# Summing the squares of a norm on VectorE, with one product with ones per block, in three norms of a two-layer backbone

**Trace summary.** One profiled execution on the slowest core, in us unless ns is written; L12 is line 12 of the kernel. 1 busy time (PEld: TensorE's weight loads), 2 busy tenths in 40 slices (PEclk: granted clock), 3 DMA queues, 4 the chain that ended last, 5 costly groups with the idle time before them and its releaser, 6 DMA issues.

```text
span 1350.7 us, 21924 instructions; the slowest of 8 cores (1336.2 to 1350.7 us)
## 1 busy us (share of the span) xinstructions
PE 1230.8 (91%) x7290; PEld 609.9 (45%) x7418; DVE 529.7 (39%) x946; ACT 581.2 (43%) x1070; POOL 146.2 (11%) x265
## 2 busy tenths in 40 slices
PE   2478989999999999999978999998999999999995
PEld 1153435444444445555544554563344444444442
DVE  0477770822210084220174341564666632117203
ACT  2386566631112275112367755664545314234121
POOL 1100600001100101100100000112111000101100
PEclk9789979999999999999989999999999999999997
DMA  8985863367866736754644553555747344847991
GB/s 199 201 176 156 139 165 64 65 105 136 148 112 112 121 63 109 142 106 86 106 109 110 116 129 70 96 94 91 131 78 119 52 75 83 142 91 116 170 229 63
DMA packets 48971, 157.86 MB, mean 117 GB/s; under 512 B 5953, under 2 KB 12129, under 8 KB 48610
## 3 DMA queue, kind: packets, MB, share of 16 engines
q0 software_dynamic: 34752, 124.17, 54.3%
q1 hardware_dynamic: 14114, 32.28, 7.2%
HBM read 265.91 MB, written 14.68 MB: 208 GB/s over the span
## 4 chain that ended last, share of the span: by engine, by line
PE 75%; DVE 7%; issue 6%; DMA 6%; ACT 4%; SPq 0%; DVEq 0%; POOL 0%; ACTq 0%; another core or an unknown queue 0%; POOLq 0%
PE ps L453 33%; PE ps L492 18%; PE ps L517 7%; PE ps L635 5%; DVE tn L1320 3%; DMA Xp<-xT_p 2%; DMA w<-adaW 2%; PE ps L652 2%; PE ps L411 2%; DMA w<-guW 1%; PE ps L588 1%; PE ps L606 1%; PE ps L741 1%; PE ps L692 1%; DVE tn L1338 1%
## 5 line engine op out<-in xcount | busy, mean ns | idle before, releaser
L453 PE MATMUL ps<-hT_p,w 128*128 128x512 bf16 x1367 | 313.5, 379 | 5.5 <-issue 2.4
L453 PEld LDWEIGHTS ps<-hT_p,w 128*128 128x128 bf16 x1408 | 131.8, 98 | 162.6 <-issue 14.0
L981 ACT ACTIVATE sq<-ps 128x512 bf16<-128x512 f32 x112 | 64.0, 571 | 255.0 <-PE ps L492 201.0
L453 PE MATMUL ps<-hT_s,w 128*128 128x512 bf16 (+1 forms) x864 | 164.5, 343 | 5.4 <-ACT hT_s L951 2.9
L492 PE MATMUL ps<-act_p,wd 128*128 128x512 bf16 x689 | 155.7, 379 | 0.9
L1002 ACT ACTIVATE sg<-ps 128x512 f32<-128x512 f32 (+1 forms) x110 | 61.4, 558 | 213.1 <-PE ps L453 213.0
L453 PEld LDWEIGHTS ps<-hT_s,w 128*128 128x128 bf16 x880 | 85.5, 98 | 77.9 <-issue 8.6
L492 PEld LDWEIGHTS ps<-act_p,wd 128*128 128x128 bf16 x704 | 68.6, 98 | 82.1
L1382 DVE TENSOR_TENSOR act_s<-sg,ps 128x512 bf16<-128x512 f32 (+1 forms) x66 | 40.1, 608 | 120.3 <-PE ps L453 119.5
L1192 ACT ACTIVATE pT_s<-ps 128x512 bf16<-128x512 f32 x112 | 63.3, 596 | 54.8 <-DVE ps L1629 34.2
L1320 DVE TENSOR_TENSOR tn<-msb_s,rst 128x512 f32<-128x512 f32 (+1 forms) x48 | 29.1, 607 | 135.4 <-ACT rst L924 135.3
(11 more groups left out here) (161 smaller groups left out, 1675.4 us busy)
## 6 DMA issues: line engine op xcount, KB each, us to landing
w<-guW POOLq DMA_DIRECT2D x77, 512.0 KB, 6.6
w<-adaW POOLq DMA_DIRECT2D x48, 512.0 KB, 9.0
wd<-dW POOLq DMA_DIRECT2D x28, 704.0 KB, 8.2
stage<-xtok_s SPq DMA_DIRECT2D x16, 512.0 KB, 18.9
w<-qkW POOLq DMA_DIRECT2D x16, 512.0 KB, 6.2
bm<-BM POOLq DMA_DIRECT2D x16, 384.0 KB, 8.5
wx<-guW POOLq DMA_DIRECT2D x11, 512.0 KB, 12.8
Xp<-xT_p SPq DMA_DIRECT2D x8, 512.0 KB, 23.8
```

The source lines that it names most:

```text
L453: m = pe.matmul(b[:, 0:w], lhsT=wt[:, half, dc], rhs=hT_t[g, blk][:, dc], start=dc == 0, stop=dc == 7)
L981: act.activation(out=t, in_=psum.tile(n)[:, 0:w], func=AF.Square).then_inc(*SQ.up(x))
```

**Timings so far.**

| what | value |
|---|---|
| median of 3 runs | 1353.04 us (1351.1 to 1354.8) |
| profiled execution, its own time | 1352.29 us |
| its span (slowest core) | 1350.7 us; cores 1336.2 to 1350.7 |
| TensorE busy | 1230.8 us (91%) |
| VectorE busy | 529.7 us (39%) |
| ScalarE busy | 581.2 us (43%) |
| s.0, 228 to 250 us: TensorE, VectorE, ScalarE busy | 20.73, 14.75, 14.69 of 22 us |
| s.0, 250 to 282 us | 31.84, 20.42, 22.80 of 32 us |
| p.a, 474 to 500 us | 24.84, 21.32, 17.43 of 26 us |
| p.a, 500 to 530 us | 27.06, 20.28, 23.11 of 30 us |
| p.1, 850 to 875 us | 24.89, 14.91, 17.18 of 25 us |
| p.1, 875 to 902 us | 23.95, 20.31, 20.76 of 27 us |

**Task.**

```python
def _rmsnorm(x, g):
    xf = x.astype(jnp.float32)
    y = xf * lax.rsqrt(jnp.mean(xf * xf, axis=-1, keepdims=True) + EPS)
    return (y * g.astype(jnp.float32)).astype(x.dtype)
...
        hp = _rmsnorm(xp, g[0]) * (1.0 + sc_mp) + sh_mp
...
        xp = xp + gt_mp * _rmsnorm(mp, g[1])
        xs = xs + gt_ms * _rmsnorm(ms, g[1])
        fp = _rmsnorm(xp, g[2]) * (1.0 + sc_fp) + sh_fp
        fs = _rmsnorm(xs, g[2]) * (1.0 + sc_fs) + sh_fs
```

**Modification.** In the norms s.0, p.a and p.1 the square of chunk 0 goes to a float32 tile `accp` (one for both blocks), and VectorE adds the squares of chunks 1 to 7 to it, the last sum into the bfloat16 tile of chunk 7. TensorE takes one product with ones per block, of that tile. The addition of chunk c stands on VectorE at step c+3 (block 0) or c+11 (block 1). The other norms stay.

```diff
+        accp = sb("accp", O_SQ, (512,), F32)
...
+        ADDED = ("s.0", "p.a", "p.1")
...
-                b = open_in(r, x) if c == 0 else r.tile(x)
-                pe.wait_ge(*SQ.of(x + (c,)))
-                m = pe.matmul(b[:, 0:w], lhsT=ones, rhs=hT_t[stg_[0], blk][:, c], start=c == 0, stop=c == 7)
+                added = stg_ in ADDED
+                if added and c < 7:
+                    return
+                b = open_in(r, x) if added or c == 0 else r.tile(x)
+                if added:
+                    pe.wait_ge(*ACP.of(x + (c,)))
+                else:
+                    pe.wait_ge(*SQ.of(x + (c,)))
+                m = pe.matmul(b[:, 0:w], lhsT=ones, rhs=hT_t[stg_[0], blk][:, c], start=added or c == 0, stop=c == 7)
...
-                    act.activation(out=hT_t[g, blk][:, c], in_=X(g, c, blk), func=AF.Square).then_inc(*SQ.up(x + (c,)))
+                    out = hT_t[g, blk][:, c]
+                    if nxt in ADDED and c == 0:
+                        out = accp[:, 0:width(g, blk)]
+                        if blk:
+                            act.wait_ge(*ACP.of((nxt, "pre", 0, 7)))
+                    act.activation(out=out, in_=X(g, c, blk), func=AF.Square).then_inc(*SQ.up(x + (c,)))
...
+                def add_square(blk, c):
+                    x = (nxt, "pre", blk)
+                    h = hT_t[g, blk][:, c]
+                    a = accp[:, 0:width(g, blk)]
+                    dve.wait_ge(*SQ.of(x + (c,)))
+                    if c > 1:
+                        dve.wait_ge(*ACP.of(x + (c - 1,)))
+                    dve.tensor_tensor(out=h if c == 7 else a, in0=a, in1=h, op=ALU.add).then_inc(*ACP.up(x + (c,)))
+
                 for k in range(1, (31 if two else 22)):
+                    if nxt in ADDED:
+                        if 1 <= k - 3 < 8:
+                            add_square(0, k - 3)
+                        if two and 1 <= k - 11 < 8:
+                            add_square(1, k - 11)
```

More of the change, by code:

```diff
@@ L80, in before @@
         return sig.of(key)
-SIGS = ("mm", "sq", "hT", "qT", "kT", "sg", "sgd", "kTs", "hp", "bsum", "msb", "lnv", "rstd", "evA", "evD", "prod", "tn", "xup", "bias", "dvec",
+SIGS = ("mm", "sq", "acp", "hT", "qT", "kT", "sg", "sgd", "kTs", "hp", "bsum", "msb", "lnv", "rstd", "evA", "evD", "prod", "tn", "xup", "bias", "dvec",
         "ca", "bbf", "fdc", "dcfix", "pT", "lnr", "rec", "oO", "stg", "xn", "xsq", "xln", "xrs", "xab", "xuv", "xu", "xsc",
@@ L145, in emit @@
         XN, XSQ, XLN, XRS, XAB, XUV, XU, XSC = (sig[n] for n in ("xn", "xsq", "xln", "xrs", "xab", "xuv", "xu", "xsc"))
+        ACP = sig["acp"]
         HP = sig["hp"]
```

**Predicted.** VectorE, nearly full in the prompt norms, was to delay the product TensorE awaits: plus 9.5 us in p.1, 9 in p.a, 2.5 in s.0, summed to plus 21, 1374 us. Predicted: 1373 us, 1361 to 1385.

**Effect.** New time over old: 1.0173, so slower.

| | before | after |
|---|---|---|
| median of the timed runs, us | 1353.03 | 1375.81 (1373.66 to 1378.35, 4 runs) |
| ratio to before, 95% interval | | 1.0173 (1.0158 to 1.0188) |
| profiled execution: its time, span of the slowest core, us | 1352.29, 1350.7 | 1375.82, 1374.0 |
| granted TensorE clock, mean of a core | 0.975 to 0.981 | 0.966 to 0.971 |

The kernel became slower by 22.8 us. In some executions the cores of one half of the chip run at a lower clock, whatever the kernel, and the ratios and intervals here leave those executions out. The slowest core is core 0 before and core 2 after.

The account below looks back on a forecast made before the run.

Parts of the forecast that it names:

- An addition was put at 0.62 us: On VectorE, one addition of 512 columns takes 0.62 us, of 288 columns 0.41: 8.7 us per prompt norm, 7.2 in s.0.
- Where the last product would move: Delay of the remaining product with ones: p.1 plus 9.5 us, p.a plus 9 net, s.0 block 0 plus 2.5.
- a microsecond given back: In p.a, a later wait of TensorE shrinks and returns a microsecond, leaving plus 9 us.
- Block 1 of s.0 caught up as said: In s.0, only block 0's last product is late; block 1 catches up, so the norm costs plus 2.5 us.
- The products removed: 42 of 48 products with ones go, some 8.5 us of TensorE's time, counted as already inside the delays of the last products.
- the sum of 1374: Whole kernel: the delays in p.1, p.a and s.0 add up to plus 21 us, giving 1374 us.
- TensorE waits in order: At the one product left per block, TensorE waits in order for the additions, all of which lie before it.
- The other side: VectorE has more room than the rows show, additions hide, fewer products and short waits bring 1342 us; faster given 0.07.

**Why the prediction was right.**

The prediction was 1373 us, 1361 to 1385, slower; measured were 1375.81 us.

**The main cause.** 42 additions were put on VectorE in stretches in which it had almost no room (busy 23.63 of 25.65 us in the norm p.1 of the kernel before), and TensorE depends on VectorE there within a few steps. In the norm p.a VectorE was busy 4.89 of the 5 us before the last sum, while TensorE stood still. The proof is the run in which the additions kept their number, order and waits and took 16 columns instead of 512 or 288: it took 1355.0 us, as the kernel before (ratio 1.0000, 0.9977 to 1.0023). And with the eight old products back and the additions left in, unused, the kernel still took 1370.81 us; p.a and p.1 kept 7.8 us each of their 10.3 and 10.6, but s.0 only 0.7 of 3.9.

**An addition was put at 0.62 us** on VectorE, from a multiplication of the same shape. Measured are 0.60 us from start to start; the record's 0.68 to 0.69 overlaps the next instruction. The Trainium skill, "VectorE: DVE Perf Modes", section "The TRN2 errata", gives 58 cycles plus one per element at 0.96 GHz for such an operation; an estimate by that page is 594 ns for 512 columns and 77 ns for 16, and the traces, with 0.60 us and 0.09 us from start to start, come near it. The same section of the Trainium skill says that this falls short of the length of a single operation and gives (N + 151)/0.96 for a float32 addition; an estimate by it is 691 and 174 ns, and the records here, 0.68 to 0.69 and 0.17 us long, agree.

**Where the last product would move.** For p.1 it was put 9.5 us later, for p.a about 10 with a microsecond given back, for s.0 (block 0) 2.65. Counted from the norm's first update, the last products moved by 8.8 us in p.1 (27.27 to 36.05), by 9.05 in p.a (30.32 to 39.37) and by 2.65 in s.0 (16.85 to 19.50). In p.1 two scalings and not one came in ahead of the last addition, and with no square behind it the way from VectorE's last instruction to the product became shorter, 0.83 us in place of 1.62. Block 1 of s.0 caught up as said, with no wait at its sum. This is the strength of the reading: count the instructions that stand in VectorE's program ahead of the one that TensorE waits for, not its 39% of the whole span.

**The products removed were taken to lie inside these shifts.** That held. With one product per block and no additions at all the kernel took 1351.14 us, ratio 0.9979 (0.9942 to 1.0016), far from the 8.5 us that the 42 products are worth on TensorE. The room was not on TensorE's side: in both prompt norms VectorE already set the time of the last product.

**What the sum left out** is TensorE's clock. Behind its waits of 4 to 6 us TensorE's granted clock was 0.50, that is 1.2 GHz, for 3 to 6 us, and was 1.00 there in the kernel before. The Trainium skill, "TensorE: Matmul & The Clock Gate", section "What's actually happening", says that the clock has these two levels and falls when the array idles; the trace agrees. What it cost shows in a run with 36 extra products of TensorE ahead of the awaited sums, in which the clock stayed up on some cores only. From the last product to the end of the stage p.a took 93.0 us at 1.00 and 95.8 at 0.51; it took 95.5 in the change and 94.2 in the kernel before. For p.1 these are 14.0, 16.8, 16.5 and 14.6. So the clock cost about 2.5 us in each prompt norm, and without it 1.2 us would have been given back in p.a, as the prediction had it, and 0.6 in p.1. That adds up: 9.05 - 1.2 + 2.5 makes 10.35 for p.a, which grew by 10.3, and 8.8 - 0.6 + 2.5 makes 10.7 for p.1, which grew by 10.6. In s.0 the stage grew by 3.9 us with a shift of 2.65; the clock fell there too, but no run shows that it makes the rest.

**The total came closer than its terms.** The shifts had been taken some 1.5 us too large, and some 5 us of clock were left out, so that the three stages grew by 24.8 us and not by 21. The median of the slowest core grew by 22.8, less than these stages, by differences in the rest of the program that no run explains. That the sum of 1374 lies within 2 us of the 1375.81 measured is partly luck; that the kernel became slower, and by which waits, is not.

**"TensorE waits in order" was only half of the reason.** The prediction spoke of the wait at the remaining product as the place where the time is lost. With that product 4 and 8 steps later the waits at it were gone, and p.a still grew by 8.1 us in place of 10.3: TensorE then waited there for banks, 6.8 us of it for those that VectorE's gate products free. (The kernel took 1375.14 us, but s.0 was disturbed by other products that moved with it.) In p.1 the later product cut the growth from 10.6 to 5.4 us. So the wait at the sum is where VectorE's lag shows first, and not, in p.a, a cost that a better place would save.

**The other side**, that VectorE finds room, the additions hide and the products removed bring 1342 us, has nothing for it: even without the additions the kernel came to 1351.14 us.

**What to carry to other kernels.**

Before moving work from a full engine to one with a small share of the whole span, look at the stretch where the work will stand: an engine with 39% overall can be full just there, and every instruction put ahead of what the full engine waits for then adds its whole start-to-start time. A matmul that fills what would otherwise be a wait costs nothing, and taking it out gains nothing; it can even lose a little, as in the norm p.1, whose stage grew by 0.9 us when the products were taken out and no additions put in, with the granted clock down to 0.72 behind the last product. When a new wait of several microseconds is forecast for TensorE, look at its granted clock behind waits of like length in other traces of the kernel and add that.

**What was not expected of the hardware.**

36 products of 128 columns, each with a weight load whose record is 98 ns long, ran in 2.17 us, 0.06 us from one to the next; the record of a weight load is no measure of the rate at which they follow each other. And in the run with additions of 16 columns a wait of 2.88 us, with waits of 1.49 and 1.53 us shortly before it, was followed by the lower clock: it was granted at 0.50 in the 2.7 us behind it and at 0.51 in the next 3 us, and the 120 value products took 16.12 us, about as long as behind the wait of 5.09 us of the change (16.21). The length of the wait alone does not tell: in the run with extra products core 2 and core 5 both waited 2.97 us ahead of the last product of p.a, and the clock in the 6 us behind it was 1.00 on one and 0.51 on the other.
